# A fused decoder layer: order of loads and norm steps, half-size FFN pieces, a residual by a diagonal on TensorE, four gate-and-up banks

### What does this kernel compute?

```python
def rmsnorm(x, g):
    xf = x.astype(jnp.float32)
    xf = xf * lax.rsqrt(jnp.mean(xf * xf, axis=-1, keepdims=True) + EPS)
    return xf.astype(x.dtype) * g

# x: (1, 1024, 1024), w_in: (1024, 1280), w_out: (1024, 1024), w_gate, w_up: (1024, 2816), w_down: (2816, 1024)
h = rmsnorm(x, g_pre_mix)
proj = h @ w_in                                   # u (512), q (8 x 64), k and v (2 x 64 each)
pool_out = multiscale_pool(u, w_pool, pool_scale)  # trailing means over 2, 4, 8, 16 less the token itself
attn_out = sliding_window_attention(q, k, v, rel_bias, sinks)   # window 128
mix = jnp.concatenate([pool_out, attn_out], axis=-1) @ w_out
x = x + rmsnorm(mix, g_post_mix)
h = rmsnorm(x, g_pre_ffn)
f = (jax.nn.silu(h @ w_gate) * (h @ w_up)) @ w_down
x = x + rmsnorm(f, g_post_ffn)
```

### Which lines change?

- The FFN's pieces are 0.5 MB instead of 1 MB, gate-and-up pieces hold two tiles of the input for both matrices, and splits run eight halves ahead (before: four pieces of two halves).
- The input of the FFN's transpose is no longer made from `x1`. TensorE accumulates in one bank the transpose of `x_own` (a matmul by the identity) and the transpose of the scaled mixer output times a diagonal matrix that holds the norm's factor of each token. `x1` itself is made later, among the splits.
- The first ten half pieces are split before the first silu; the first hidden tile is transposed in the middle of the third group. Gate and up use four PSUM banks instead of two.
- `hold_clock` runs 4 matmuls instead of 9, and none between the transposes.
- The first piece of `w_q` is loaded ahead of the last one of `w_kv`. Table loads of ScalarE, the copy of q, the last piece of the pooling input and the first attention product change places.
- The weights are laid out for these pieces, outside the kernel.

```diff
@@ -62,10 +62,10 @@
 for _g in range(GROUPS):
-    PIECES += [("gate_up", 2 * _g + i, 2, 1024) for i in range(2)]
+    PIECES += [("gate_up", 4 * _g + i, 1, 1024) for i in range(4)]
     if _g >= LAG:
-        PIECES += [("down", _g - LAG, 2, 1024)]
-PIECES += [("down", GROUPS - 2, 2, 1024)]
+        PIECES += [("down", 2 * (_g - LAG) + c, 1, 1024) for c in range(FF_TILES)]
+PIECES += [("down", 2 * (GROUPS - 2) + c, 1, 1024) for c in range(FF_TILES)]
 PIECES += [("last", h, 1, 1024) for h in range(2)]
...
@@ -87,9 +87,8 @@
 WARM_UP = 18
-HOLD_CLOCK = 9
-HOLD_BETWEEN = 1
-AHEAD = 4
+HOLD_CLOCK = 4
+AHEAD = 8
...
@@ -103,7 +102,7 @@
 BANK_X1 = (3, 4, 5, 6)
-BANK_GATE_UP = (7, 0)
+BANK_GATE_UP = (7, 0, 1, 2)
 BANK_HID = (3, 4)
...
@@ -165,6 +164,7 @@
         kv_tok = sb("kv_tok", [P, 2, 4 * HEAD_DIM])
+        diag = kv_tok[:, 0, 0:P]
         k_t = sb("k_t", [P, 2, TOK])
...
@@ -295,8 +295,9 @@
             load_piece(PIECE[("kv", 2)])
+            load_piece(PIECE[("q", 0)])
             load_piece(PIECE[("kv", 3)])
-            for i in range(4):
+            for i in range(1, 4):
                 load_piece(PIECE[("q", i)])
...
@@ -377,20 +378,20 @@
             nc.scalar.activation(x_root, x_mean, ACT.Sqrt).then_inc(rooted, 1)
+            load_table(ACT.Exp)
             high(PIECE[("q", 0)])
             high(PIECE[("q", 1)])
-            load_table(ACT.Exp)
             high(PIECE[("q", 2)])
...
             high(PIECE[("u", 1)])
+            await_used(act, PIECE[("q", 3)])
+            act.wait_ge(rs_ready, 2)
+            nc.scalar.activation(q_tok[:, :], ps[:, BANK_Q, :], ACT.Copy, scale=rs_q).then_inc(q_ready, 1)
...
             nc.scalar.activation(bias[:, :, PREV, :], near_bias, ACT.Identity, bias=before).then_inc(before_ready, 1)
-            await_used(act, PIECE[("q", 3)])
-            act.wait_ge(rs_ready, 2)
-            nc.scalar.activation(q_tok[:, :], ps[:, BANK_Q, :], ACT.Copy, scale=rs_q).then_inc(q_ready, 1)
             high(PIECE[("u", 2)])
...
@@ -414,9 +415,9 @@
             exponentials(1)
-            probs_by_keys(0)
             await_used(act, PIECE[("u", 3)])
             nc.scalar.activation(u_tok[:, OWN, :], ps[:, BANK_U[OWN], :], ACT.Copy, scale=rs_of[OWN]).then_inc(u_own_ready, 1)
+            probs_by_keys(0)
             high(PIECE[("out", 0)])
...
@@ -430,16 +431,16 @@
                 high(PIECE[("out", i)])
-            load_table(ACT.Sqrt)
-            high(FFN_PIECES[0])
-
             def square_mean(src, total, done):
...
+            high(FFN_PIECES[0])
+            load_table(ACT.Sqrt)
+            high(FFN_PIECES[1])
             await_used(act, PIECE[("out", 4)])
             square_mean(ps[:, BANK_OUT[0], :], mix_sum[:, 0:1], out_squared)
-            high(FFN_PIECES[1])
+            high(FFN_PIECES[2])
             await_used(act, PIECE[("out", 7)])
...
@@ -451,34 +452,37 @@
                                      scale=g_pre_ffn[:, t:t + 1]).then_inc(x1_hi, 1)
-            high(FFN_PIECES[2])
+            for at in range(3, 10):
+                high(FFN_PIECES[at])
             act.wait_ge(x1_ready, 4)
...
             load_table(ACT.Silu)
-            high(FFN_PIECES[3])
             def silu_of(g):
-                await_used(act, PIECE[("gate_up", 2 * g + 1)])
+                await_used(act, PIECE[("gate_up", 4 * g + 3)])
                 if g == 0:
...
                     act.wait_ge(hid_ready, g - 1)
-                nc.scalar.activation(silu[:, g % 2, :], ps[:, BANK_GATE_UP[g % 2], 0:FF], ACT.Silu,
+                nc.scalar.activation(silu[:, g % 2, :], ps[:, BANK_GATE_UP[g % 4], 0:FF], ACT.Silu,
                                      scale=x1_rs).then_inc(silu_ready, 1)
...
+            silu_of(0)
             for at, n in enumerate(FFN_PIECES):
                 what, i, _, _ = PIECES[n]
-                if what == "gate_up" and i % 2 == 1:
-                    silu_of(i // 2)
-                    if i > 1:
-                        hidden_hi(i // 2 - 1)
-                if at + AHEAD < len(FFN_PIECES):
+                if what == "gate_up" and i % 4 == 3 and i > 3:
+                    silu_of(i // 4)
+                    if i > 7:
+                        hidden_hi(i // 4 - 1)
+                if what == "gate_up" and i == 9:
+                    hidden_hi(0)
+                if 10 <= at + AHEAD < len(FFN_PIECES):
                     high(FFN_PIECES[at + AHEAD])
...
@@ -615,16 +619,18 @@
             low(FFN_PIECES[0])
-
+            low(FFN_PIECES[1])
             dve.wait_ge(g_mix_ready, 1)
...
             nc.vector.tensor_tensor(scaled[:, 0:HALF], ps[:, BANK_OUT[0], :], g_mix[:, 0:HALF], ALU.mult).then_inc(out_scaled, 1)
-            dve.wait_ge(out_squared, 2)
-            nc.vector.tensor_tensor(scaled[:, HALF:D], ps[:, BANK_OUT[1], :], g_mix[:, HALF:D], ALU.mult).then_inc(out_scaled, 1)
             dve.wait_ge(mix_rooted, 1)
...
             dve.wait_ge(mix_rs_ready, 1)
+
+            nc.vector.tensor_scalar(diag, ident, mix_rs, None, ALU.mult).then_inc(diag_ready, 1)
+            dve.wait_ge(out_squared, 2)
+            nc.vector.tensor_tensor(scaled[:, HALF:D], ps[:, BANK_OUT[1], :], g_mix[:, HALF:D], ALU.mult).then_inc(out_scaled, 1)
...
@@ -639,22 +645,29 @@
-            for i in range(4):
-                residual(i)
-            for i in range(4):
-                ffn_input_lo(i)
-            low(FFN_PIECES[1])
+            ffn_input_lo(0)
+            ffn_input_lo(1)
             low(FFN_PIECES[2])
+            ffn_input_lo(2)
+            ffn_input_lo(3)
+            low(FFN_PIECES[3])
+            low(FFN_PIECES[4])
+            residual(0)
+            residual(1)
+            low(FFN_PIECES[5])
+            residual(2)
+            residual(3)
+            for at in range(6, 10):
+                low(FFN_PIECES[at])
             dve.wait_ge(x1_rooted, 1)
             nc.vector.reciprocal(x1_rs, x1_root).then_inc(x1_rs_ready, 1)
-            low(FFN_PIECES[3])
             dve.wait_ge(x1_rs_ready, 1)
...
                     dve.wait_ge(hidt_full, g - 1)
-                nc.vector.scalar_tensor_tensor(out=hid[:, g % 2, :], in0=ps[:, BANK_GATE_UP[g % 2], FF:2 * FF], scalar=x1_rs,
+                nc.vector.scalar_tensor_tensor(out=hid[:, g % 2, :], in0=ps[:, BANK_GATE_UP[g % 4], FF:2 * FF], scalar=x1_rs,
                                                in1=silu[:, g % 2, :], op0=ALU.mult, op1=ALU.mult).then_inc(hid_ready, 1)
...
@@ -662,15 +675,17 @@
+            hidden(0)
             for at, n in enumerate(FFN_PIECES):
                 what, i, _, _ = PIECES[n]
-                if what == "gate_up" and i % 2 == 1:
-                    hidden(i // 2)
-                    if i > 1:
-                        hidden_lo(i // 2 - 1)
-                if at + AHEAD < len(FFN_PIECES):
+                if what == "gate_up" and i % 4 == 3 and i > 3:
+                    hidden(i // 4)
+                    if i > 7:
+                        hidden_lo(i // 4 - 1)
+                if what == "gate_up" and i == 9:
+                    hidden_lo(0)
+                if 10 <= at + AHEAD < len(FFN_PIECES):
                     low(FFN_PIECES[at + AHEAD])
-
             hidden_lo(GROUPS - 1)
...
@@ -828,9 +843,8 @@
+            pool_input(3)
             transpose_probs(0)
-            pool_input(3)
-            attend(0)
             pe.wait_ge(u_own_ready, 1)
...
@@ -840,6 +854,7 @@
             last.then_inc(pooled_full, 1)
+            attend(0)
             transpose_probs(1)
...
@@ -873,24 +888,29 @@
+
+            for t in range(KD):
+                nc.tensor.matmul(ps[:, BANK_X1[t // 2], P * (t % 2):P * (t % 2) + P], x_own[:, P * t:P * t + P], ident,
+                                 start=t % 2 == 0, stop=False)
             hold_clock(HOLD_CLOCK)
-            for i in range(4):
-                pe.wait_ge(x1_ready, i + 1)
+            pe.wait_ge(diag_ready, 1)
+            for t in range(KD):
+                pe.wait_ge(out_scaled, t // 4 + 1)
+                last = nc.tensor.matmul(ps[:, BANK_X1[t // 2], P * (t % 2):P * (t % 2) + P], scaled[:, P * t:P * t + P], diag,
+                                        start=False, stop=t % 2 == 1)
+                if t % 2 == 1:
+                    last.then_inc(x1t_full, 1)
+
+            def gate_up(g, i):
+                n = PIECE[("gate_up", 4 * g + i)]
+                if g >= 4 and i == 0:
+                    pe.wait_ge(hid_ready, g - 3)
+                await_lo(n)
                 for k in range(2):
-                    last = nc.tensor.transpose(ps[:, BANK_X1[i], P * k:P * k + P], x1[:, 256 * i + P * k:256 * i + P * k + P], ident)
-                last.then_inc(x1t_full, 1)
-                hold_clock(HOLD_BETWEEN)
-
-            def gate_up(g, i):
-                n = PIECE[("gate_up", 2 * g + i)]
-                if g >= 2 and i == 0:
-                    pe.wait_ge(hid_ready, g - 1)
-                await_lo(n)
-                for k in range(4):
-                    t = 4 * i + k
```

(34 more changed lines are left out.)

### Where does the old version spend its time?

How to read it: one execution, slowest core, us unless ns; L and a number is a source line. 1 busy time by engine, 2 the same in 40 slices (tenths; PEclk the granted TensorE clock), 3 DMA queues, 4 the chain that set the end, 5 groups by cost and what they waited for, 6 DMA issues and landing times.

```text
span 171.0 us, 1945 instructions; the slowest of 8 cores (167.4 to 171.0 us)
## 1 busy us (share of the span) xinstructions
PE 160.9 (94%) x703; PEld 130.4 (76%) x703; DVE 129.1 (75%) x152; ACT 113.7 (67%) x145; POOL 7.9 (5%) x11
## 2 busy tenths in 40 slices
PE   7859999999999999999999999999999999999960
PEld 7748787568788877888888888888888888888840
DVE  0466876997896898999878688778868778788333
ACT  3417784849999599976747766766756775776430
POOL 1300032000000051000000000000000000000000
PEclk9999888889998888888888888888888888899999
DMA  4799999999999999999999999999999992000003
GB/s 147 210 322 313 313 356 312 339 344 354 305 343 322 326 321 331 303 339 354 343 331 343 341 360 337 347 341 316 353 347 347 349 329 104 2 0 0 0 0 125
DMA packets 9085, 46.90 MB, mean 274 GB/s; under 512 B 1010, under 2 KB 1138, under 8 KB 4980
## 3 DMA queue, kind: packets, MB, share of 16 engines
q1 hardware_dynamic: 8930, 46.70, 81.5%
q10 hardware_dynamic: 146, 0.09, 0.2%
HBM read 46.26 MB, written 0.52 MB: 274 GB/s over the span
## 4 chain that ended last, share of the span: by engine, by line
PE 84%; DVE 5%; DMA 5%; ACT 1%; SPq 1%; issue 1%; DVEq 0%
PE ps L694 24%; PE ps L696 24%; PE ps L695 24%; DMA x_halo<-x 5%; PE ps L724 3%; DVE split L505 3%; PE ps L902 2%; PE ps L873 1%; PE ps L791 1%; PE ps L805 1%; DVE xg L638 1%; PE ps L815 1%; PE ps L708 1%; PE ps L825 1%; ACT split L353 1%
## 5 line engine op out<-in xcount | busy, mean ns | idle before, releaser
L505 DVE TENSOR_TENSOR split<-raw,split 128x2048 fp32r<-128x2048 f32 (+1 forms) x46 | 90.8, 1986 | 20.5 <-ACT split L353 20.4
L353 ACT CAST split<-raw 128x2048 fp32r<-128x2048 f32 (+1 forms) x46 | 75.6, 1647 | 20.2 <-PE ps L696 17.4
L694 PE MATMUL ps<-split,xg 128*128 128x512 f32 x104 | 45.6, 439 | 0.1
L695 PE MATMUL ps<-split,xg 128*128 128x512 f32 x104 | 44.7, 429 | 0.0
L696 PE MATMUL ps<-split,xg 128*128 128x512 f32 x104 | 44.6, 429 | 0.0
L694 PEld LDWEIGHTS ps<-split,xg 128*128 128x128 f32 x104 | 22.4, 216 | 5.4 <-DVE split L505 0.8
L694 PE MATMUL ps<-split,mix_t 128*128 128x512 f32 x60 | 26.0, 433 | 0.0
L696 PEld LDWEIGHTS ps<-split,xg 128*128 128x128 f32 x104 | 22.4, 216 | 4.6
L695 PEld LDWEIGHTS ps<-split,xg 128*128 128x128 f32 x104 | 22.5, 216 | 4.2
L696 PE MATMUL ps<-split,mix_t 128*128 128x512 f32 x60 | 25.0, 416 | 0.0
L695 PE MATMUL ps<-split,mix_t 128*128 128x512 f32 x60 | 25.0, 416 | 0.0
(11 more groups left out here) (102 smaller groups left out, 123.0 us busy)
## 6 DMA issues: line engine op xcount, KB each, us to landing
raw<-w_gate_up SPq DMA_DIRECT2D x22, 1024.0 KB, 15.8
raw<-w_down SPq DMA_DIRECT2D x10, 1024.0 KB, 15.2
raw<-w_out SPq DMA_DIRECT2D x8, 512.0 KB, 17.4
raw<-w_q SPq DMA_DIRECT2D x4, 512.0 KB, 10.8
raw<-w_u SPq DMA_DIRECT2D x4, 512.0 KB, 15.0
raw<-w_kv SPq DMA_DIRECT2D x4, 256.0 KB, 8.0
raw<-w_last SPq DMA_DIRECT2D x2, 512.0 KB, 13.7
x_own<-x SPq DMA_DIRECT2D x2, 256.0 KB, 3.7
```

The costliest lines, as they stand in the source:

```text
L353: last = nc.scalar.copy(half(n, HI), whole(n))
L505: last = nc.vector.tensor_tensor(half(n, LO), whole(n), half(n, HI).bitcast(F32), ALU.subtract)
L694: nc.tensor.matmul(to, x[HI], w[HI], start=start, stop=False)
L695: nc.tensor.matmul(to, x[HI], w[LO], start=False, stop=False)
```

### How long did it take before?

| | before |
|---|---|
| time, median of 2 runs | 171.85 us (171.63 to 172.08) |
| profiled execution, its own time | 172.75 us |
| its span, slowest core | 171.0 us |
| spans of the 8 cores | 167.4 to 171.0 us |
| mean granted TensorE clock of that core | 0.867 |
| TensorE busy (matmuls) | 160.9 us, 94% |
| VectorE busy | 129.1 us, 75% |
| ScalarE busy | 113.7 us, 67% |
| DMA | 46.90 MB, mean 274 GB/s |
| chain of work that ended last | TensorE 84%, VectorE 5%, DMA 5%, ScalarE 1% |

### Faster or slower?

The kernel now needs 4.2% more time.

| | before | changed |
|---|---|---|
| time, median | 172.09 us (171.32 to 172.64, 10 runs) | 178.57 us (177.94 to 179.89, 12 runs) |
| ratio | | 1.042 (1.037 to 1.048) |
| profiled execution, its own time | 172.75 us | 177.94 us |
| its span, slowest core | 171.0 us | 176.2 us |
| mean granted TensorE clock of that core | 0.867 | 0.875 |

The change makes the kernel 6.5 us slower by the two medians. The two profiled executions differ by 5.2 us, in time as in span.

The account below looks back on a forecast made before the run. From about 50 us on TensorE, busy without a break at clock 0.81, was taken to bound the kernel. 171.85 + 1.7 (net stall) - 1.0 (risen clock) - 0.5 (reordering) = 172.05, so 172.0 us, range 169.3 to 174.2.

Parts of the forecast that it names:

- the clock was to give back 1.0 us after the wait: After TensorE's stall in the FFN the clock may rise from 0.81 to 0.97, giving 1.0 us if held for 10 us.
- The wait itself: After the third gate-and-up group, TensorE done by 78.8 us stalls 3.3 us for VectorE's low part at 82.1; net 1.7 later.
- the reordered loads and attention steps: Attention steps and loads in their new order were put at minus 0.5 us, plus or minus as much.
- VectorE's start into its chain: VectorE's work up to the low part of the first hidden tile was counted from 58.8 us, ending at 82.1 with waits.
- The handover to the FFN: Before gate and up, one small diagonal operation replaces the residual on the path: first gate matmul at 59.4 instead of 60.35 us.

### Why was the prediction wrong?

I forecast 172.0 us with a range of 169.3 to 174.2 and "within 2%" as the likeliest; the kernel took 178.6 us, against 172.1 before. The two traces differ by 5.2 us; the other 1.3 us of the 6.5 lies in which executions were profiled.

**The main cause of the 6.5 us** is TensorE's wait at the end of the third gate-and-up group, together with the fall of its clock behind it. VectorE works through its list in order, and in the changed list five half-piece splits stand ahead of the second hidden product and two more ahead of the low part of the first hidden tile. TensorE waits 1.5 and 2.1 us for the two and starts the first product with `w_down` at 82.8 instead of 80.1 us; then the clock stands at 0.5 and the next 14 matmuls take 6.1 instead of 3.7 us. That is 5.1 us; the faster stretch behind it gives 0.7 back, and 0.8 is lost at the end, which makes the 5.2. On other cores than this slowest one the clock stood at 0.5 for about half as long. The cause was tested on other chips. On cores at a clock of 0.82 the changed kernel took 180.4 to 180.7 us and the kernel before 174.2 to 175.7; with these two results moved ahead of the splits, and nothing else changed, they took 175.0 to 177.6. With the loads let go alone, they took 180.4 to 181.9, and with both, 175.8 and 175.9. No undoing was timed on a chip whose mean clock is 0.87, as where the change was compared, so there the share of each part is read from the trace and not tested.

**The step that failed: the clock was to give back 1.0 us after the wait.** I took it that after a stall the clock may rise, and that a higher clock for 10 us would follow at once. After the wait it fell to 0.5 first, which cost 2.5 us, and only then gave 0.7 us back over the twenty matmuls behind: 1.8 us lost instead of 1.0 won. That is 2.8 of the 5.0 us of the miss (the traces differ by 5.2 us, and I had 0.2). It did rise in another place, where I had put nothing: it was 1.00 from 59 to 74 us, with TensorE busy, and the three groups of gate and up ended 1.5 us earlier (near 78.5 instead of 80.0), 0.3 of it by their earlier start. With the wait filled by unused matmuls no stretch at 0.5 followed it, and the matmuls stood 0.23 us apart instead of 0.43: the standstill makes the fall.

The Trainium skill says the same in "TensorE: Matmul & The Clock Gate", section "HAM oscillation — how this bites in real kernels": waits between bursts of matmuls let the gate fall back to half rate, so that the next burst starts cold. The trace agrees, with 0.427 us between matmuls of 512 columns; the same page, section "Wait — 56ns, not 53.3ns?", gives 426.7 ns at 1.2 GHz.

**The wait itself was right in place and nearly in size.** I had the low part of the first hidden tile ready at 82.1 us and a wait of 3.3 us in all; the trace has 82.7 and 3.6. Against the kernel before I had TensorE 1.7 us late there, less 0.5 us for the reordered loads and attention steps, so 1.2; it was 2.6. That is the second part of the miss, 1.4 us. A part of it is a misread row: I put the kernel before at 80.4 us at this point, and it started the product at 80.13. The rest is VectorE's start into its chain at 59.5 instead of 58.8 us, and the 0.5 us, which did not come through.

**The handover to the FFN became longer, not shorter.** I expected the first gate matmul at 59.4 instead of 60.35 us, and it came at 60.0, but only because the projection out ended 0.9 us earlier (54.9 instead of 55.9 us). From its end to the first gate matmul it is 5.1 us, before 4.5. The diagonal was ready at 56.7 us, but TensorE reached the products with it only at 58.1: the transposes of the input into the bank took 2.3 us and the four holding matmuls 1.3 us, where I had thought only of VectorE's chain. First the kernel before, then the changed one:

```profile
55.88 2.53 PE L873 MATMUL ps<-mix_t 128*128 128x512 f32 x9
```

```profile
54.93 2.30 PE L893 MATMUL ps<-fst,x_own 128*128 128x128 f32 x16
...
56.44 0.29 DVE L631 TENSOR_SCALAR kv_tok<-fst,norm 128x128 f32<-128x128 f32 x1
...
56.96 1.32 PE L888 MATMUL ps<-mix_t 128*128 128x512 f32 x4
58.11 2.09 PE L899 MATMUL ps<-kv_tok,x_halo 128*128 128x128 f32 x16
```

**The end of the kernel had no term.** I wrote that TensorE runs at 0.81 from 50 us on. In the trace before it is at 1.00 from 148 us to its last matmul at 165; in the changed kernel this stretch lasts only from 160 to 171. At 0.23 instead of 0.26 us a matmul that is about the 0.8 us left of the 5.2.

**Two more terms were missing,** which cost nothing where the clock stays at 0.82. First, the residual moved from 57.6 to 65 us and later, and the load queue waits for it ahead of the last norm's gains: its wait grew from 11.7 to 23.4 us, the loads fell silent for 8 us and ended near 155 instead of 142 us. Second, the 0.5 MB loads move 324 to 331 GB/s on the eight cores, the 1 MB loads 337 to 343. At a clock of 0.82 neither costs time: holding the loads in the kernel before left such cores at 175.2 and 175.7 us, halving them at 173.9 to 174.9. Where the change was compared, the late loads may count by the later rise of the clock at the end, those 0.8 us; that was not tested. Near full clock both cost time. Holding the loads in the kernel before made 172 us of 162, letting them go in the changed kernel made 168 us of 177.5, and halving them in the kernel before made 172 us of 166 to 167.

### What carries over to other kernels?

Work done ahead in an in-order list delays every small result that stands behind it: count the splits between a result and the engine that waits for it, and never let the tight engine's list run further ahead than the waiting engine can bridge. A wait of TensorE can cost more than its length: here waits of 1.5 and 2.1 us in a row were followed by up to 6 us at half clock, so price both. Where a load queue waits for a computed value, moving that value later moves every load behind it; put such a load where its wait has long been met.

### What was not expected of the hardware?

- The same kernel, before the change, takes 172.1 us on one chip, 162.0 on a second and 164.6 to 167.0 on a third. Mean clocks are 0.86 to 0.89 on the first and 0.97 to 1.0 on the others, and the limit moves with it, from TensorE to the loads: the change costs 4.2% on the one and 7.3% on another, for different reasons.
- The Trainium skill ("TensorE: Matmul & The Clock Gate", section "Seeing it yourself") says that dense matmuls on a third core of a die take the whole die to 13/16 of the clock. Here, in 14 of 20 executions of the kernel before on two chips, all eight cores ran densely with mean clocks of 0.97 to 1.0; in four of the others two cores of a die stood at 0.82 while the other two had 0.93 or more, and only in two did a whole die stand at 0.82 to 0.84. The measurement decides.
- On the chip with the low clock the four cores of one die had a clock of 1.00 from 62 to 70 us, when the loads were silent, and 0.81 in the kernel before. But the silence alone does not make it. On the profiled core the rise came at 59.0 us, with the loads still at 369 GB/s, behind 4 us in which TensorE did matmuls of 128 columns and only four of 512. The other die shows it the other way round: in the kernel before its cores stood at 1.00 from 66 to 70 us with the loads at 332 to 344 GB/s, and in the changed kernel they had a mean of 0.88 to 0.90 from 62 to 70 us with the loads silent. What moves the clock between 0.81 and 1.00 stays open.
